# Two-part fp32 weights: the low part formed by an accumulating DMA in place of a GpSimd subtraction

## The chip, the cores and the metric

One core of one Trainium2 chip runs the whole program. The metric is the device time of one execution in microseconds (us). Median, lowest and highest of several runs are given.

## What is computed

Three transformer-like layers over 528 tokens (16 meta tokens and 512 of the input), model width 1024, all in float32: a differential attention layer, a latent attention layer with 16 heads, a mixing layer (convolution and sliding-window attention), each followed by a gated MLP of inner width 2816. Nearly all the arithmetic is in products with weights. In short:

```
h = h + diff_attention(rms_norm(h)) @ w_o
h = h + (silu(conv(xn @ w_in_a)) * (xn @ w_in_b)) @ w_out        # conv_ffn, three times in all
h = h + mla_attention(rms_norm(h @ w_dq) @ w_uq, shared latent k, v) @ w_o
x = x + (sigmoid(g_conv) * y_conv + sigmoid(g_attn) * y_attn) @ w_mix_out
return rms_norm(x)
```

## The kernel before

**Two-part products.** TensorE (PE) gets its operands in fp32r. Each operand is split into a high part (the fp32 value rounded to fp32r) and a low part (the value less its high part), and a product is made of three matmuls: `passes` does high x high (L797), weight high x activation low (L798) and weight low x activation high (L799).

**The weight stream.** All weights lie in HBM as one stream of 334 tiles ("halves") of 128 x 1024 fp32, 512 KB each, in the order in which they are used. Tile j goes through these steps:

1. SyncE (SP) loads it into raw buffer j % 4 of `w_raw` (`load_half`, L690). It waits on `lo_ready`, that is until the low part of tile j - 4 has been formed out of the same buffer.
2. ScalarE (ACT) writes the high part, `w_hi[:, ring(j), :]`, a copy of `w_raw` that rounds (`hi_part`, L2246; `hi_after`, L2254). It waits on `raw_loaded` and on `half_done`: PE must have finished tile j - 4, which had the same slot of `w_hi` and `w_lo`. Each of those has four slots.
3. GpSimd (POOL) writes the low part, `w_lo[:, ring(j), :] = w_raw - w_hi`, in four instructions of 128 x 256 (`lo_part`, L731), and then counts `lo_ready` up.
4. PE waits once per tile on `lo_ready` and runs 8 blocks of 128 x 128 with their three matmuls, on 528 tokens in two chunks of 264 (48 matmuls), on 516 in two of 258, or on 512 in one chunk (24 matmuls; 18 where the last group of an MLP has 6 blocks only).

```
def hi_part(j, i=0, stride=4):
    act.wait_ge(raw_loaded[j % 4], 16 * (j // 4 + 1) + 4 * stride * i)
    wait(act, half_done, j - 3 + stride * i)
    A.activation(w_hi[:, ring(j), :], w_raw[:, j % 4, :], ACT.Copy).then_inc(hi_ready, 1)
```

ACT issues `hi_part(j + 3)` at about the time at which PE begins tile j, among its other work (activations, squares, exponentials), in an order written out by hand.

**Down phases.** Six times (first tiles 56, 80, 148, 172, 282 and 306, 8 tiles each), the down projection of an MLP is done in a fast form with seven products for a pair of tiles, 28 in all. Its weights are "chunks" of 128 x 512: their sums come from DVE (VectorE), their high parts from ACT (`hi_chunk`, L2263), their low parts from POOL (`lo_chunk`, L751) and for two of seven from DVE. The three tiles behind such a phase have their high parts written in the phase, by `hi_after` (L2254), which waits until PE has used up the chunks in the slot.

**Other stages named below.** In the second attention (`head_b`) ACT copies and exponentiates (L2522, L2529) with a few `hi_part` calls between heads. In the last group of the second MLP (`last_residual1`, tiles 192 to 199) a tile has 18 matmuls, and ACT writes `x_hi` and two squares for each tile (L2363, L2367, L2368) beside its high part.

Of the kernel before, what the change touches and what calls it, by code (L numbers as in the profile page):

```python
# [47 lines left out]
KKV = 2  # L48
# [84 lines left out]
C_A11, C_S1, C_S2, C_A12, C_S3, C_S4, C_A22 = range(7)  # L133
CHUNK = HW // 2
SUM_AT = {C_S3: 0, C_S4: 1}
SUM_BANK = {C_S1: 6, C_S2: 7}
# [11 lines left out]
def chunk_slot(d, p, c):  # L148

    return (2 * ring(d.j) + 7 * p + c) % 8  # L150


# [94 lines left out]
def program(nc, x_t, stream, params, positions, out):  # L247
    tabs_dram = nc.inline_tensor(rotary_tables(), "rotary_tables").ap()
    consts_dram = nc.inline_tensor(shape_constants(), "shape_constants").ap()
    with ExitStack() as ctx:  # L250
# [158 lines left out]
        hi_ready = sem("hi_ready")  # L409
        lo_ready = sem("lo_ready")  # L410
        first_hi_done = sem("first_hi_done")
        first_lo_done = sem("first_lo_done")
# [223 lines left out]
        def hi_at(d, p, c):  # L636

            return (hi_ready, d.j + 2 * p + 2) if c == C_A22 else (chunk_hi, 24 * d.s + 6 * p + c + 1)

        def lo_at(d, p, c):  # L640

            if c == C_A22:
                return lo_ready, d.j + 2 * p + 2
# [42 lines left out]
        def _(sp):  # L686
            def load_half(j, i=0):

                wait(sp, lo_ready, j - 3 + 4 * i)
                sp.dma_start(w_raw[:, j % 4, :], stream[j + 4 * i]).then_inc(raw_loaded[j % 4], 16)  # L690

            for j in range(4):
# [3 lines left out]
                if j == 2:  # L696
                    load_half(1)
            for j in range(2, 4):
                load_half(j)
            with sp.Fori(0, HALVES // 4 - 1) as i:  # L700
                for j in range(4, 8):
                    load_half(j, i)
            for j in range(HALVES // 4 * 4, HALVES):
                load_half(j)
# [19 lines left out]
        def _(pool):  # L724
            def lo_part(j, i=0, ordered=True):
                pool.wait_ge(hi_ready, j + 1 + 4 * i)
                if ordered:
                    wait(pool, half_done, j - 3 + 4 * i)
                for c in range(0, HW, HW // LO_CUTS):
                    cols = slice(c, c + HW // LO_CUTS)  # L730
                    last = nc.gpsimd.tensor_tensor(w_lo[:, ring(j), cols], w_raw[:, j % 4, cols],  # L731
                                                   w_hi[:, ring(j), cols].bitcast(F32), ALU.subtract)
                last.then_inc(lo_ready, 1)

            def lo_parts(j, end):

                with pool.Fori(0, (end - j) // 4) as i:
                    for m in range(4):
                        lo_part(j + m, i)
                for m in range(j + (end - j) // 4 * 4, end):  # L740
                    lo_part(m)

# [29 lines left out]
            for d in DOWNS.values():  # L772
# [8 lines left out]
                for j in range(d.j + KD, begun):  # L781
                    lo_part(j, 0, False)
            lo_parts(begun, HALVES)
# [9 lines left out]
        def _(pe):  # L793
# [19 lines left out]
            def pair_blocks(j, tl, m, n, blocks, xh, xl, T, ready, b0=0, b1=KD):  # L813

                bank, t0, width = chunks(T)[n]
                if not n and not b0:
                    pe.wait_ge(lo_ready, j + m + 1)
                    wait(pe, tile_taken, tl + m - 1)
# [141 lines left out]
            def last_tiles(j, tl, blocks):  # L960

                for n in range(2):
                    for m in range(WHOLE, KD):
                        if n == 0:
                            pe.wait_ge(lo_ready, j + m + 1)
                        elif m < WHOLE + 2:
# [10 lines left out]
            def latent_blocks(m, b0, b1):  # L977

                if not b0:
                    pe.wait_ge(lo_ready, J_DD + m + 1)  # L980
                    pe.wait_ge(tile_taken, TL_DD + m - 1)
# [9 lines left out]
            def attention_blocks(m, b0, b1):  # L991

                j = J_AO + m // 2
                if not b0:
                    pe.wait_ge(lo_ready, j + 1)
                    pe.wait_ge(tile_taken, TL_AO + m - 1)
# [29 lines left out]
            def piece_a(hd, p, summed=None):  # L1026
# [9 lines left out]
                for k in range(KD):  # L1036
                    b = KD * m + k
                    if not c and (k == 0 or b % 6 == 0):
                        pe.wait_ge(lo_ready, J_A + 4 * hd + b // 6 + 1)
                    last = passes(ps[:, bank, 0:CH], J_A + b // 6, b % 6, x_hi, x_lo, k,  # L1040
# [100 lines left out]
            def piece_b(piece):  # L1141

                kind, j = piece[0], J_P + half_of(piece)
                wait(pe, piece_taken, PIECES.index(piece))
                pe.wait_ge(lo_ready, j + 1)
                pe.wait_ge(x_ready, X_CKV + (KKV if kind == "k" else KKV + KQ))
# [181 lines left out]

            pe.wait_ge(lo_ready, J_B + KKV)
            pe.wait_ge(x_ready, X_CKV + KKV)  # L1330
# [80 lines left out]
        def _(dve):  # L1411
# [606 lines left out]
            query_low(6), query_low(7)  # L2018
            dve.wait_ge(lo_ready, J_DD + 3)
            hi_k, lo_k = [w[:, ring(J_DD + 2), :].rearrange("p (b n) -> p b n", b=KD)[:, :, NOPE:QB].bitcast(F32)  # L2020
# [211 lines left out]
        def _(act):  # L2232
# [4 lines left out]
            def log_exp_tables():  # L2237
                A.preload_act_table_set("natural_log_exp_and_others")

            def hi_part(j, i=0, stride=4):  # L2240

# [3 lines left out]
                wait(act, half_done, j - 3 + stride * i)  # L2245
                A.activation(w_hi[:, ring(j), :], w_raw[:, j % 4, :], ACT.Copy).then_inc(hi_ready, 1)  # L2246

            def hi_after(d, m):
# [4 lines left out]
                act.wait_ge(*free_at(d, 7 * FAST_PAIRS + 2 * m + 1))  # L2253
                A.activation(w_hi[:, ring(j), :], w_raw[:, j % 4, :], ACT.Copy).then_inc(hi_ready, 1)  # L2254

# [592 lines left out]
```

## Time and profile before

| | |
|---|---|
| median of 3 runs | 2035.09 us (2034.62 to 2036.34) |
| span of the profiled execution | 2033.9 us |
| the profiled execution's own time | not listed apart; the median is 1.2 us above the span |
| granted TensorE clock, mean | 0.999 |
| busy: PE / PEld / DVE / ACT / POOL | 2016.7 / 1805.5 / 1318.0 / 852.1 / 1162.8 us |
| DMA | 183.06 MB, mean 90 GB/s |

The span runs from the first to the last instruction of one profiled execution. PE is matmuls, PEld its weight loads, which overlap them. A matmul's recorded end is modelled, and neighbouring matmuls overlap in the records, so a busy PE is read by its count of matmuls in a stretch as well.

### The profile page before, as it was taken

Reading aid. Unit: us, or ns where it says so; the run is one execution under the profiler, and the core shown is the slowest. Engines: PE = TensorE matmul, PEld = TensorE weight load, DVE = VectorE, ACT = ScalarE, POOL = GpSimd, SP = SyncE. Lnnn points to the kernel's source line nnn. Section 1 sums busy time; section 2 is a strip of 40 time slices with the busy share of each in tenths; the row PEclk is TensorE's granted clock in tenths of the full one; section 3 lists DMA queues with packets and bytes.
Section 4 is the critical chain, followed back from the end, with each engine's and each line's share of the span. In section 5 each row is a group of like instructions: output and inputs, shape, how many; then the busy total and the mean of one; then the engine's idle time right before and its main releaser. Section 6 shows DMA issues by size and latency. Waiting matters only on the chain.

```text
span 2033.9 us, 37421 instructions
## 1 busy us (share of the span) xinstructions
PE 2016.7 (99%) x13376; PEld 1805.5 (89%) x13376; DVE 1318.0 (65%) x2199; ACT 852.1 (42%) x1499; POOL 1162.8 (57%) x1395
## 2 busy tenths in 40 slices
PE   9999999999999999999999999999999999999998
PEld 8889899999999988899999998777788888988987
DVE  7677757857746768856857768865512447857654
ACT  5444534432423477724432425344422234433433
POOL 6544356676666612146576767744445457666755
PEclk9999999999999999999999999999999999999999
DMA  5222122132233311122232233322222222232322
GB/s 189 74 73 82 53 83 93 63 125 93 74 121 108 105 32 43 33 89 84 72 125 96 97 98 104 107 81 83 83 93 93 93 84 93 83 124 83 125 83 83
DMA packets 51986, 183.06 MB, mean 90 GB/s; under 512 B 5648, under 2 KB 7824, under 8 KB 51856
## 3 DMA queue, kind: packets, MB, share of 16 engines
q1 hardware_dynamic: 50304, 178.87, 26.8%
q10 hardware_dynamic: 1552, 2.42, 0.4%
q8 instruction: 87, 1.43, 0.3%
q14 instruction: 43, 0.35, 0.1%
HBM read 179.17 MB, written 2.10 MB: 89 GB/s over the span
## 4 chain that ended last, share of the span: by engine, by line
PE 95%; DVE 2%; issue 1%; ACT 1%; DMA 1%; POOL 1%; SPq 0%; DVEq 0%; ACTq 0%
PE ps L797 25%; PE ps L798 25%; PE ps L799 24%; PE ps L921 3%; PE ps L922 3%; PE ps L923 3%; PE ps L1170 2%; PE ps L1187 1%; PE ps L1080 1%; PE ps L1180 1%; PE ps L1111 1%; DMA w_raw<-stream 1%; PE ps L1095 1%; PE ps L869 1%; POOL w_lo L751 1%
## 5 line engine op out<-in xcount | busy, mean ns | idle before, releaser
L731 POOL TENSOR_TENSOR w_lo<-w_raw,w_hi 128x256 fp32r<-128x256 f32 x1140 | 961.3, 876 | 752.0 <-ACT w_hi L2246 742.1
L797 PE MATMUL ps<-x_hi,w_hi 128*128 128x264 f32 (+2 forms) x2504 | 824.2, 329 | 0.6 <-POOL w_lo L762 0.6
L798 PE MATMUL ps<-x_lo,w_hi 128*128 128x264 f32 (+2 forms) x2504 | 814.8, 325 | 0.0
L799 PE MATMUL ps<-x_hi,w_lo 128*128 128x264 f32 (+2 forms) x2504 | 813.5, 325 | 0.0
L797 PEld LDWEIGHTS ps<-x_hi,w_hi 128*128 128x128 f32 x2504 | 471.9, 188 | 50.5 <-issue 5.4
L798 PEld LDWEIGHTS ps<-x_lo,w_hi 128*128 128x128 f32 x2504 | 471.5, 188 | 41.9 <-issue 0.2
L799 PEld LDWEIGHTS ps<-x_hi,w_lo 128*128 128x128 f32 x2504 | 472.0, 189 | 39.4
L2246 ACT ACTIVATE w_hi<-w_raw 128x1024 fp32r<-128x1024 f32 x267 | 278.1, 1049 | 68.2 <-PE ps L799 52.5
L797 PE MATMUL ps<-g_hi,w_hi 128*128 128x264 f32 (+3 forms) x648 | 208.2, 321 | 1.0 <-DVE g_lo L1905 1.0
L798 PE MATMUL ps<-g_lo,w_hi 128*128 128x264 f32 (+3 forms) x648 | 206.2, 318 | 0.0
L799 PE MATMUL ps<-g_hi,w_lo 128*128 128x264 f32 (+3 forms) x648 | 205.9, 318 | 0.0
L2383 ACT ACTIVATE scratch<-scratch,par 128x512 f32<-128x512 f32 (+1 forms) x66 | 54.2, 821 | 342.1 <-DVE scratch L1630 342.1
L751 POOL TENSOR_TENSOR w_lo<-w_raw,w_hi 128x256 fp32r<-128x256 f32 x144 | 126.4, 905 | 74.6 <-ACT w_hi L2263 74.2
L797 PEld LDWEIGHTS ps<-g_hi,w_hi 128*128 128x128 f32 x648 | 122.1, 188 | 11.7 <-DVE g_lo L1905 1.4
L798 PEld LDWEIGHTS ps<-g_lo,w_hi 128*128 128x128 f32 x648 | 122.1, 188 | 9.2
L799 PEld LDWEIGHTS ps<-g_hi,w_lo 128*128 128x128 f32 x648 | 122.2, 189 | 8.6
L921 PE MATMUL ps<-g_hi,w_hi 128*128 128x256 f32 (+1 forms) x384 | 108.3, 282 | 1.6 <-DVE h L1556 1.6
L2180 DVE TENSOR_TENSOR scratch<-ps,acc 128x512 f32<-128x512 f32 x46 | 31.8, 691 | 120.3 <-PE ps L799 120.3
L922 PE MATMUL ps<-g_lo,w_hi 128*128 128x256 f32 (+1 forms) x384 | 108.5, 283 | 0.0
L923 PE MATMUL ps<-g_hi,w_lo 128*128 128x256 f32 (+1 forms) x384 | 108.3, 282 | 0.0
L1636 DVE SCALAR_TENSOR_TENSOR scratch<-scratch,par 128x512 f32<-128x512 f32 (+1 forms) x66 | 53.9, 817 | 70.9 <-ACT scratch L2383 70.9
L1644 DVE TENSOR_TENSOR scratch<-ps,r 128x512 f32<-128x512 f32 (+1 forms) x66 | 46.0, 696 | 77.5 <-PE ps L799 77.4
(278 smaller groups left out, 3050.3 us busy)
## 6 DMA issues: line engine op xcount, KB each, us to landing
w_raw<-stream SPq DMA_DIRECT2D x334, 512.0 KB, 3.5
h<-x_t SPq DMA_DIRECT2D x4, 528.0 KB, 6.9
out_t<-h SPq DMA_DIRECT2D x6, 256.0 KB, 2.3
scratch<-rotary_tables ACTq DMA_DIRECT2D x4, 264.0 KB, 5.5
out_t<-h ACTq DMA_DIRECT2D x2, 256.0 KB, 2.5
par<-params ACTq DMA_DIRECT2D x1, 342.0 KB, 4.7
scratch<-positions ACTq DMA_DIRECT2D x1, 256.0 KB, 2.6
cst<-shape_constants ACTq DMA_DIRECT2D x1, 193.0 KB, 6.2
```

Source lines behind the costliest of these rows:

```text
L731: last = nc.gpsimd.tensor_tensor(w_lo[:, ring(j), cols], w_raw[:, j % 4, cols], w_hi[:, ring(j), cols].bitcast(F32), ALU.subtract)
L751: last = nc.gpsimd.tensor_tensor(chunks_lo[:, slot, cols], src[:, cols], chunks_hi[:, slot, cols].bitcast(F32), ALU.subtract)
L797: nc.tensor.matmul(out_ap, w_hi[:, s, c], xh[:, k, cols], start=first, stop=False)
L798: nc.tensor.matmul(out_ap, w_hi[:, s, c], xl[:, k, cols], start=False, stop=False)
L799: return nc.tensor.matmul(out_ap, w_lo[:, s, c], xh[:, k, cols], start=False, stop=last)
L921: nc.tensor.matmul(out_ap, wh, xh, start=opens and q == 0, stop=False, skip_group_check=True)
L922: nc.tensor.matmul(out_ap, wh, xl, start=False, stop=False, skip_group_check=True)
L923: last = nc.tensor.matmul(out_ap, wl, xh, start=False, stop=q == 3, skip_group_check=True)
L1636: V.scalar_tensor_tensor(conv[:, 0:Tn], a_pad[:, c0 + 1:c0 + 1 + Tn], tap(1), conv[:, 0:Tn], ALU.mult, ALU.add).then_inc(conv_step, 1)
L1644: V.tensor_tensor(cut(b_val[:, 0:Tn], Tn), result(j + 1, Tn), cut(r[:, c0:T], Tn), ALU.mult).then_inc(tile_taken, 1)
L2246: A.activation(w_hi[:, ring(j), :], w_raw[:, j % 4, :], ACT.Copy).then_inc(hi_ready, 1)
L2383: A.activation(conv[:, 0:Tn], a_pad[:, T - Tn:T], ACT.Identity, bias=par[:, bass.ds(b + 2 * i, 1)], scale=par[:, bass.ds(o + 2 * i, 1)]).t ...
```

## The change

Tiles 0 to 3 and all chunks stay as they are. For each of the other 282 tiles (334 less 4, less 48 in the down phases):

- ACT, right behind the high part, writes a second time from `w_raw`, with scale -1, into `w_lo`: the negated high part. Only then does it count `hi_ready` up (`split_half`).
- POOL issues a DMA in place of its four subtractions: it adds `w_raw` (as the source) onto `w_lo` (as the destination), element by element, in SBUF (`add_raw`). The DMA counts one of four new semaphores, `lo_added[ring(j)]`.
- Whoever waited for the low part (PE before a tile, SP before the load of tile j + 4, DVE once at the rope weights) waits on that semaphore (`lo_part_at`).
- The loops of SP's loads and POOL's low parts are written out, with no loop instruction.

```
-            def lo_part(j, i=0, ordered=True):
-                pool.wait_ge(hi_ready, j + 1 + 4 * i)
-                if ordered:
-                    wait(pool, half_done, j - 3 + 4 * i)
+            def add_raw(j):
+
+                pool.wait_ge(hi_ready, j + 1)
+                nc.gpsimd.dma_start(w_lo[:, ring(j), :].bitcast(F32), w_raw[:, j % 4, :], accum_op=ALU.add
+                                    ).then_inc(lo_added[ring(j)], 16)
+
+            def lo_part(j):
+                pool.wait_ge(hi_ready, j + 1)
...
+            def load_half(j):
+
+                if j >= 4:
+                    sp.wait_ge(*lo_part_at(j - 4))
+                sp.dma_start(w_raw[:, j % 4, :], stream[j]).then_inc(raw_loaded[j % 4], 16)
...
+        def lo_part_at(j, i=0):
+
+            if j < ADDED_FROM:
+                return lo_ready, j + 1
+            if pair_of(j):
+                d, p = pair_of(j)
+                return lo_ready, ADDED_FROM + KD * d.s + 2 * p + 2
+            return lo_added[ring(j)], 16 * (added_before(j) + 1) + 16 * i
...
+            def split_half(j):
+
+                last = A.activation(w_hi[:, ring(j), :], w_raw[:, j % 4, :], ACT.Copy)
+                if j >= ADDED_FROM:
+                    last = A.activation(w_lo[:, ring(j), :], w_raw[:, j % 4, :], ACT.Copy, scale=-1.0)
+                last.then_inc(hi_ready, 1)
...
-                pe.wait_ge(lo_ready, j + 1 + 4 * i)
+                pe.wait_ge(*lo_part_at(j, i))
...
-                A.activation(w_hi[:, ring(j), :], w_raw[:, j % 4, :], ACT.Copy).then_inc(hi_ready, 1)
+                split_half(j)
```

How instructions move, on two engines. **GpSimd, from the first tile to the first down phase.** L762 and L731 are the subtractions of tile 0 and of the others, L737 and L244 the loop. Before:

```order
L762 ISA
L762 TENSOR_TENSOR w_lo<-w_raw,w_hi 128x256 x4
L731 TENSOR_TENSOR w_lo<-w_raw,w_hi 128x256 x12
L737 UNCONDITIONAL_BRANCH
L737 ISA
L244 REGISTER_ALU
L731 TENSOR_TENSOR w_lo<-w_raw,w_hi 128x256 x4
L726 REGISTER_ALU
L244 REGISTER_ALU
L731 TENSOR_TENSOR w_lo<-w_raw,w_hi 128x256 x4
```

And now (L780 and L752 are the subtractions, L745 the adding DMA, L769 the first chunk's):

```order
L780 ISA
L780 TENSOR_TENSOR w_lo<-w_raw,w_hi 128x256 x4
L752 TENSOR_TENSOR w_lo<-w_raw,w_hi 128x256 x12
L745 DMA w_lo<-w_raw 128x1024 x52
L769 TENSOR_TENSOR w_lo<-w_raw,w_hi 128x256 x4
L769 TENSOR_TENSOR w_lo<-scratch,w_hi 128x256 x4
```

Twelve subtractions (tiles 1 to 3) are kept, those of tiles 4 to 55 have become 52 DMA issues in a row.

**ScalarE in `last_residual1`.** L2246 is the high part, L2363 `x_hi`, L2367 and L2368 the squares. Before:

```order
L2246 ACTIVATE w_hi<-w_raw 128x1024
L2363 ACTIVATE x_hi<-h,small 128x512
L2367 ACTIVATE sq<-h 128x512
L2368 ACTIVATE scratch<-h,par 128x512
L2246 ACTIVATE w_hi<-w_raw 128x1024
L2363 ACTIVATE x_hi<-h,small 128x512
L2367 ACTIVATE sq<-h 128x512
```

And now (L2264 the high part, L2266 the negated one, L2392, L2396 and L2397 the other three):

```order
L2264 ACTIVATE w_hi<-w_raw 128x1024
L2266 ACTIVATE w_lo<-w_raw 128x1024
L2392 ACTIVATE x_hi<-h,small 128x512
L2396 ACTIVATE sq<-h 128x512
L2397 ACTIVATE scratch<-h,par 128x512
L2264 ACTIVATE w_hi<-w_raw 128x1024
L2266 ACTIVATE w_lo<-w_raw 128x1024
L2392 ACTIVATE x_hi<-h,small 128x512
L2396 ACTIVATE sq<-h 128x512
```

Each tile has one more pass of 128 x 1024 over ScalarE, ahead of the next tile's `x_hi`.

## Rows read from the trace of the kernel before

**Rows 1.** The page, parts 1 and 3: engines, and the loads' queue.

```profile
PE 2016.7 (99%) x13376; PEld 1805.5 (89%) x13376; DVE 1318.0 (65%) x2199; ACT 852.1 (42%) x1499; POOL 1162.8 (57%) x1395
...
q1 hardware_dynamic: 50304, 178.87, 26.8%
```

**Rows 2.** Waits of PE over the span: total us, times, longest.

```profile
PE ps L797 <- DVE g_lo L1905: 1.0, 2, 0.8
...
PE ps L797 <- POOL w_lo L762: 0.6, 1, 0.6
```

**Rows 3.** The page, part 5: GpSimd's subtractions and ScalarE's high parts.

```profile
L731 POOL TENSOR_TENSOR w_lo<-w_raw,w_hi 128x256 fp32r<-128x256 f32 x1140 | 961.3, 876 | 752.0 <-ACT w_hi L2246 742.1
...
L2246 ACT ACTIVATE w_hi<-w_raw 128x1024 fp32r<-128x1024 f32 x267 | 278.1, 1049 | 68.2 <-PE ps L799 52.5
```

**Rows 4.** Line L690, the loads of the weight stream: who waited, issue to landing.

```profile
  DVE ps L1524: 15.2, 6
  ACT w_hi L2263: 13.4, 6
...
DMA to landing us min/median/max: 3.2/3.5/11.6
```

**Rows 5.** Timeline of ScalarE at the end of the third down phase (start, us).

```profile
1033.10 1.05 ACT L2254 ACTIVATE w_hi<-w_raw 128x1024 fp32r<-128x1024 f32 x1
...
1035.92 1.05 ACT L2254 ACTIVATE w_hi<-w_raw 128x1024 fp32r<-128x1024 f32 x1
```

**Rows 6.** Timeline of PE there: its last chunk matmul, then the next tile.

```profile
1040.96 0.28 PE L923 MATMUL ps<-form_hi,w_lo 128*128 128x256 f32 x1
1041.08 0.28 PE L797 MATMUL ps<-x_hi,w_hi 128*128 128x258 f32 x1
```

**Rows 7.** Stretches: busy (instructions) of PE, PEld, DVE, ACT, POOL; clock, DMA, GB/s.

```profile
600.00:650.00 50.00, 50.00 (x413) 50.00 (x412) 26.56 (x34) 16.88 (x19) 30.46 (x37) 1.00 0.29 95
1247.51:1272.66 25.15, 25.15 (x109) 20.36 (x109) 22.53 (x25) 18.92 (x28) 22.82 (x22) 1.00 0.35 113
```

**Rows 8.** Timeline of ScalarE in the tiles of 18 matmuls.

```profile
1248.64 1.04 ACT L2246 ACTIVATE w_hi<-w_raw 128x1024 fp32r<-128x1024 f32 x1
1249.59 0.70 ACT L2363 ACTIVATE x_hi<-h,small 128x512 fp32r<-128x512 f32 x1
...
1251.34 1.04 ACT L2246 ACTIVATE w_hi<-w_raw 128x1024 fp32r<-128x1024 f32 x1
...
1256.63 0.72 ACT L2363 ACTIVATE x_hi<-h,small 128x512 fp32r<-128x512 f32 x1 [1.39 <-DVE h L1680]
```

**Rows 9.** Timeline of PE there: the first matmul of tile 196.

```profile
1255.70 0.40 PE L797 MATMUL ps<-g_hi,w_hi 128*128 128x512 f32 x1
```

**Rows 10.** Timeline of ScalarE in the second attention.

```profile
770.47 1.06 ACT L2246 ACTIVATE w_hi<-w_raw 128x1024 fp32r<-128x1024 f32 x1
771.44 1.17 ACT L2529 ACTIVATE scratch<-ps 128x640 f32<-128x640 f32 x2
772.50 0.70 ACT L2522 ACTIVATE scratch<-ps,small 128x528 f32<-128x528 f32 x1
```

**Rows 11.** Second attention: high parts, a wait of PE, the stretch (as in 7).

```profile
L2246 ACT ACTIVATE w_hi<-w_raw x9: 1039/1057/1061, 728.2 to 848.6; 128x1024 fp32r<-128x1024 f32 x9
...
PE ps L1187 <- ACT scratch L2522: 0.3, 1, 0.3
700.00:870.00 170.00, 168.07 (x1371) 143.71 (x1371) 126.31 (x388) 120.66 (x300) 34.23 (x45) 1.00 0.12 38
```

**Rows 12.** Lines L1447 and L1905: DVE durations, ns min/median/max.

```profile
L1447 DVE TENSOR_TENSOR g_lo<-scratch,g_hi x76: 691/1107/1133, 311.7 to 1993.5; 128x512 fp32r<-128x512 f32 x42, 128x528 fp32r<-128x528 f32 x14, 128x516 fp32r<-128x516 f32 x8, 128x528 f32 x6
L1905 DVE TENSOR_TENSOR g_lo<-scratch,g_hi x8: 691/699/1122, 104.8 to 255.8; - x4, 128x528 fp32r<-128x528 f32 x4
```

**Rows 13.** Timeline of DVE before the last block of the first tile pair.

```profile
255.78 1.12 DVE L1905 TENSOR_TENSOR g_lo<-scratch,g_hi 128x528 fp32r<-128x528 f32 x1
```

More of the change, by code:

```diff
@@ L134 @@
 CHUNK = HW // 2
+ADDED_FROM = 4
 SUM_AT = {C_S3: 0, C_S4: 1}
@@ L150, in chunk_slot, with pair_of, added_before @@
     return (2 * ring(d.j) + 7 * p + c) % 8
+def pair_of(j):
+    return next(((d, (j - d.j) // 2) for d in DOWNS.values() if d.j <= j < d.j + KD), None)
+def added_before(j):
+    return len([k for k in range(ADDED_FROM, j) if not pair_of(k) and ring(k) == ring(j)])
 def after_down(j):
@@ L410, in program @@
         lo_ready = sem("lo_ready")
+        lo_added = [sem(f"lo_added{i}") for i in range(4)]
         first_hi_done = sem("first_hi_done")
@@ L686, in _ @@
         def _(sp):
-            def load_half(j, i=0):
-                wait(sp, lo_ready, j - 3 + 4 * i)
-                sp.dma_start(w_raw[:, j % 4, :], stream[j + 4 * i]).then_inc(raw_loaded[j % 4], 16)
+            def load_half(j):
+                if j >= 4:
+                    sp.wait_ge(*lo_part_at(j - 4))
+                sp.dma_start(w_raw[:, j % 4, :], stream[j]).then_inc(raw_loaded[j % 4], 16)
             for j in range(4):
@@ L697, in _ @@
                     load_half(1)
[L698 to L703, printed above, removed]
+            for j in range(2, HALVES):
                 load_half(j)
@@ L735, in lo_parts @@
             def lo_parts(j, end):
[L737 to L741, printed above, removed]
+                for m in range(j, end):
+                    add_raw(m)
             def lo_chunk(d, p, c):
@@ L781, in _ @@
                 for j in range(d.j + KD, begun):
-                    lo_part(j, 0, False)
+                    add_raw(j)
             lo_parts(begun, HALVES)
@@ L816, in pair_blocks @@
                 if not n and not b0:
-                    pe.wait_ge(lo_ready, j + m + 1)
+                    pe.wait_ge(*lo_part_at(j + m))
                     wait(pe, tile_taken, tl + m - 1)
@@ L964, in last_tiles @@
                         if n == 0:
-                            pe.wait_ge(lo_ready, j + m + 1)
+                            pe.wait_ge(*lo_part_at(j + m))
                         elif m < WHOLE + 2:
@@ L979, in latent_blocks @@
                 if not b0:
-                    pe.wait_ge(lo_ready, J_DD + m + 1)
+                    pe.wait_ge(*lo_part_at(J_DD + m))
                     pe.wait_ge(tile_taken, TL_DD + m - 1)
@@ L994, in attention_blocks @@
                 if not b0:
-                    pe.wait_ge(lo_ready, j + 1)
+                    pe.wait_ge(*lo_part_at(j))
                     pe.wait_ge(tile_taken, TL_AO + m - 1)
@@ L1038, in piece_a @@
                     if not c and (k == 0 or b % 6 == 0):
-                        pe.wait_ge(lo_ready, J_A + 4 * hd + b // 6 + 1)
+                        if isinstance(hd, int):
+                            pe.wait_ge(*lo_part_at(J_A + 4 * hd + b // 6))
+                        else:
+                            pe.wait_ge(lo_added[b // 6], 16 * hd)
                     last = passes(ps[:, bank, 0:CH], J_A + b // 6, b % 6, x_hi, x_lo, k,
@@ L1144, in piece_b @@
                 wait(pe, piece_taken, PIECES.index(piece))
-                pe.wait_ge(lo_ready, j + 1)
+                pe.wait_ge(*lo_part_at(j))
                 pe.wait_ge(x_ready, X_CKV + (KKV if kind == "k" else KKV + KQ))
@@ L1327, in _ @@
                     norm_sum(ACC[N_KV] + 1, T1)
-            pe.wait_ge(lo_ready, J_B + KKV)
+            for j in range(J_B, J_B + KKV):
+                pe.wait_ge(*lo_part_at(j))
             pe.wait_ge(x_ready, X_CKV + KKV)
@@ L2253, in hi_after @@
                 act.wait_ge(*free_at(d, 7 * FAST_PAIRS + 2 * m + 1))
-                A.activation(w_hi[:, ring(j), :], w_raw[:, j % 4, :], ACT.Copy).then_inc(hi_ready, 1)
+                split_half(j)
             def hi_chunk(d, p, c):
```

4 lines of the change are left out of this document (2 added, 2 removed).

## The prediction

> **What bounds the kernel now.** I read the page's busy shares first: PE is busy 2016.7 us of a span of 2033.9 us [rows 1]. So all waits of PE together are 17.2 us, and no change of the other engines can win more than that. Then the waits of PE: only 0.6 us, once, were put down to a low part of GpSimd, and that was tile 0, which the change leaves alone [rows 2]. GpSimd, which loses its work here, was itself waiting: 752 us of idle time before its subtractions, 742 of them for ScalarE's high part [rows 3]. Its 57% is thus not on the path. The question is only whether what takes its place stays off the path too.
>
> **GpSimd's subtractions.** 282 tiles x 4 = 1128 of the 1140 instructions of L731 go, 1128/1140 x 961.3 = 951 us of busy time [rows 3]. PE did not wait for them: worth nothing by themselves. GpSimd keeps the chunks and gets 282 DMA issues. Behind an issue that waits for a high part there stand in its queue only the next tiles' issues or the chunks, which need later high parts anyway.
>
> **ScalarE's second pass.** 282 x 1.05 us = 296 us more, taking the high part's own mean for a pass of the same shape [rows 3]; ScalarE goes from 852 to about 1150 us. I price it in three places.
>
> *Ordinary tiles*: 413 matmuls in 50 us at 48 a tile are 5.8 us a tile, ScalarE busy 16.9 of 50 us [rows 7]. With 8.6 more passes it is at 26 of 50. Hidden: 0.
>
> *Tiles of 18 matmuls*: six of them take 25.15 us [rows 7], 4.19 us each. ScalarE's turn is high part, `x_hi` and two squares, 2.70 us from one high part to the next where it does not wait, and 1.39 us of wait where it does [rows 8]. 2.70 + 1.05 = 3.75 is still below 4.19: 0, though only just.
>
> *Second attention*: ScalarE is busy 120.7 of 170 us, and PE has only 1.9 us idle [rows 11]. Nine high parts fall in it [rows 11], some between copies and exponentials without a gap, as at 770.47 [rows 10]. PE already waits 0.3 us for such an exponential there [rows 11]. The bounds are 0 and 9 x 1.05 = 9.4 us. I take 1.5 us: one whole pass where PE already waits, and half of one for all other places, since elsewhere PE has always enough queued. It is nearer to the lower bound because PE was never starved by eight of the nine.
>
> **The adding DMA.** The trace has none, so its latency X, from ScalarE's count to its landing, is bounded from both sides. The nearest row is a load of the same 512 KB from HBM: 3.2 us at the fastest, 3.5 in the median, 11.6 at the longest [rows 4]. The add cannot well be below 3.2. Above, three full passes over the bytes, one after another (read the source, read the destination, write), would be 3 x 3.5 = 10.5. For its use of the engines: the loads' queue took 26.8% of the span, 545 us, for 178.87 MB [rows 1], which is 1.6 us for each 512 KB. I take X = 3.5 + 1.6 (one more read) + 0.2 for a busy queue = 5.3 us, nearest to the measured transfer, as nothing says that the passes can't overlap.
>
> The Trainium skill (DMA: Bandwidth & Descriptors, Anatomy of one DMA) puts a DMA that GpSimd issues at about 2 us plus its bytes at 436 GB/s. By that X would be an estimated 3.2 us, or 4.4 with both reads, and the term of tile 196 below would be 0, the sum 1.1.
>
> How much can X be? Where a high part is early, much. The tightest places that I found are these. *Behind a down phase*: the high part of tile 156 ends at 1033.10 + 1.05 = 1034.15, PE begins the tile at 1041.08 [rows 5, 6]. Less the second pass, 5.9 us are left for X. There are six such places (the first two have 0.3 us more). *Tile 196*, in the group of 18 matmuls: its high part ends at 1249.68, and PE starts it at 1255.70 [rows 8, 9]; 4.97 us are left. With X = 5.3 PE waits 0.3 us there, and nothing behind a down phase. The next tiles of that group get up to 2 x 1.05 us of ScalarE's delay, but had more room. Cost: +0.3 us; at 3.2 us it is 0.
>
> The next load into the raw buffer now starts after 1.05 + 5.3 us in place of about 4 x 0.88 = 3.5, so 2.9 us later. The loads' own row shows that only chunk work ever waited for a load, behind the chunks' subtractions, which stay; L2246 is not among the waiters [rows 4]. Price 0.
>
> **DVE.** An instruction of the same shape on L1447 lasts 691 or 1107 ns, on L1905 691 or 1122 [rows 12], and the long ones stand beside GpSimd's work. With that gone DVE gains tens of us off the path. On it, I find one: the `g_lo` at 255.78, 1.12 us [rows 13], for which PE waits (1.0 us in two waits [rows 2]). 1.12 - 0.70 = -0.4 us.
>
> The Trainium skill (SBUF — State Buffer, Who interferes with whom) says that a DVE instruction with two SBUF inputs contends with a GpSimd instruction that reads SBUF, for a port pair held for the whole instruction. The trace agrees: 691 against 1107 ns. By the same section the pair also speaks against this change: GpSimd can't write the descriptors of its DMAs while DVE holds the pair in a 2-port mode. That is the fourth rival.
>
> **Sum.** 1.5 + 0.3 - 0.4 = +1.4 us on the profiled span of 2033.9, which lies 1.2 us below the median of the runs shown. On the median: 2035.1 + 1.4 = **2036.5 us**. The likeliest case's own range is 2033 to 2041: the attention's term from 0 to 6, X from 3.2 to 5.9, DVE's gain up to 2. A measurement here can tell about 0.2% (4 us) from no change.
>
> **Rivals.**
>
> 1. *The add is slow, but keeps up* (X from 6.5 to 10.5). For: nothing in the trace excludes it, and the bound is far. At X = 8.1 each of six down phases ends in a wait of 8.1 - 5.9 = 2.2 us, 13 together; tile 196 and its neighbours 3; about as much as the down phases again, 10, at some ten tiles in the MLPs that have up to two us more room. +26: 2062 us. It decides from X = 5.9 on. 13%.
> 2. *The adds cannot keep up.* A tile lasts 5.8 us, and its load takes 1.6 of the DMA engines' time; the add may take 4.2. Three passes of 1.6 would be 4.9, in all 6.5: 0.7 to 1.0 us for each of some 230 tiles, about +190, 2225 us. Against: it needs the add at a third of the load's rate. 8%.
> 3. *ScalarE becomes the bound* in the second attention, at nearly its upper bound: +8, 2043 us. Against: 71% + 6% busy. 4%.
> 4. *DVE holds back GpSimd's issues.* Each late by up to one DVE instruction, 1.1 us: X = 6.4, so six waits of 0.5 us and 1.4 at tile 196, with the attention's 1.5: +5 or 6, 2041 us. For: DVE is busy 27 of 50 us in ordinary tiles [rows 7]; against: it needs the longest instruction at just those seven places. 6%.
> 5. *Faster*: DVE's shorter instructions shorten waits that the records hide, in the two attentions, by a third of the 17.2 us of idle time: about -5, 2030 us. Against: only 2 of PE's waits [rows 2] name an instruction that GpSimd stretched. 7%.
>
> **How the numbers follow.** The forecast case has 62%; in a fifth of it (12%) the attention's term and X together pass 4 us. Slower by over 0.2%: 12 + 13 + 8 + 4 + 6 = 43%. Faster by over 0.2%: 7%. Within 0.2%: 50%. The range of 8 in 10, 2031 to 2062, holds the forecast case, rivals 3 and 4, half of rivals 1 and 5, and leaves out rival 2.
>
> **What the profile of the changed kernel would show.** GpSimd busy some 200 us and DVE below 1260; ScalarE about 1150. The DMAs `w_lo<-w_raw` 4.5 to 6 us from issue to landing: over 6.5 is rival 1, and then PE's waits name them behind the down phases. DMA's busy share in ordinary tiles about 0.6: near 1 is rival 2, with fewer than 413 matmuls in 50 us. L1447's median at 0.70 us. PE waits for ScalarE in the second attention about 1 us, not 8. The forecast is wrong if PE's busy-free time grows past 22 us, or falls below 13.

## The result and the profile after

The changed kernel takes 2045.74 us in the median of 4 runs (2043.84 to 2048.5), beside 2034.86 us (2034.35 to 2036.34, 4 runs) for the kernel before on the same chip: a ratio of 1.0055, 95% interval 1.0041 to 1.0069. It is slower, by 10.9 us or 0.55%: little, but clear of the noise. The four runs spread more than the kernel before does, and their mean granted clock goes with the time: 0.999 with 2043.84, 0.998 with 2045.1 and 2046.39, 0.997 with 2048.5. The profiled execution is that last one; its span, 2046.7 us, is 12.8 us above the span of before.

The page of the kernel after, busy shares and DMA queues; they answer to [rows 1]:

```profile
PE 2022.0 (99%) x13376; PEld 1806.8 (88%) x13376; DVE 1152.2 (56%) x2199; ACT 1114.5 (54%) x1781; POOL 458.2 (22%) x549
...
q0 software_dynamic: 40608, 147.87, 39.9%
q1 hardware_dynamic: 50304, 178.87, 25.8%
```

PE is idle for 24.7 us in place of 17.2. GpSimd is down from 1162.8 to 458.2 us, DVE from 1318.0 to 1152.2, ScalarE up to 1114.5. The new queue, q0, holds the adds: 39.9% of 2046.7 us by 282 adds is 2.90 us of the 16 DMA engines for each. A load of the same 512 KB takes 25.8% of 2046.7 by 334, with the q1 queue taken as loads alone, 1.58 us.

The page's groups of the adding DMA and ScalarE's second pass, after:

```profile
L745 POOL DMA_DIRECT2D w_lo<-w_raw x282 | 245.6, 871 | 1440.4 <-ACT w_lo L2266 1406.2
...
L2266 ACT ACTIVATE w_lo<-w_raw 128x1024 fp32r<-128x1024 f32 x282 | 294.2, 1043 | 0.0
```

Waits of PE over the span, after (total us, times, longest):

```profile
PE ps L815 <- DMA w_lo<-w_raw: 6.7, 7, 1.9
PE ps L1208 <- ACT scratch L2551: 1.6, 4, 0.9
PE ps L1201 <- DVE scratch L1861: 1.1, 1, 1.1
```

Before, no wait of PE named a low part behind tile 0 [rows 2]. Now seven do, 6.7 us. The line of the adds and the line of the loads say how long the transfers take, after:

```profile
L745 POOL DMA_DIRECT2D w_lo<-w_raw x282: 850/859/1144, 24.2 to 2021.0; - x141
...
DMA to landing us min/median/max: 4.5/5.6/9.5
```

```profile
L712 SPq DMA_DIRECT2D w_raw<-stream x334: 327/328/655, 1.2 to 2010.3; - x167
...
DMA to landing us min/median/max: 3.3/4.3/12.0
```

The loads' median went from 3.5 us [rows 4] to 4.3. For the adds, the landings in the trace less the ends of ScalarE's passes give the prediction's X: 4.77 us at the least, 5.97 in the median, 7.4 for the slowest tenth, 9.77 at the most.

**Where the 12.8 us lie.** The starts of the 13376 matmuls of both traces, one by one, show every step by which the kernel after falls behind or catches up (us of the kernel before):

| place | step |
|---|---|
| start; `g_lo` at 256.95; down phases at 417.3 and 552.8; 707.7 | -0.6, -0.4, -0.7, -0.9, -0.4 |
| first tile behind down phases 1 to 6: tiles 64, 88, 156, 180, 290, 314 | +0.3, +1.1, +0.5, +0.9, +0.3, +2.1 |
| second attention, 710 to 838 | +1.5 |
| tile 196 (1255.70) | +2.1 |
| matmuls at half clock behind tile 196 and behind tile 314 | +1.6, +1.6 |
| last four tiles, 2007 to 2014 | +1.7 |
| behind the last matmul | +0.9 |
| smaller steps | +1.2 |

The 0.9 us at the end are GpSimd's. Its last instruction, a DRAIN, starts 1.69 us behind the last matmul in both traces. It lasts 1.51 us before and 6.26 us after, and the program ends just behind it. In `e_tight` below, where the last four tiles have no add, it lasts 4.87 us and the end comes as early as before.

Stretches of the kernel after (columns as in [rows 7]): ordinary tiles, the end of the third down phase, tile 196 and what follows it, the end of the last down phase and what follows it.

```profile
600.00:650.00 50.00, 50.00 (x413) 50.00 (x412) 23.29 (x35) 25.51 (x29) 7.88 (x10) 1.00 0.79 188
1036.00:1040.00 4.00, 4.00 (x36) 4.00 (x36) 0.94 (x2) 3.14 (x4) 1.73 (x2) 1.00 1.00 312
1040.00:1044.00 4.00, 3.71 (x31) 3.51 (x30) 1.20 (x3) 3.16 (x4) 0.86 (x1) 1.00 1.07 211
1255.00:1260.00 5.00, 3.07 (x15) 2.15 (x13) 3.67 (x6) 5.00 (x7) 0.86 (x1) 1.00 1.00 223
1259.90:1264.50 4.60, 4.52 (x13) 3.57 (x14) 1.02 (x2) 3.84 (x6) 1.33 (x2) 0.63 1.05 264
...
1929.00:1932.00 3.00, 1.18 (x11) 0.97 (x9) 0.92 (x2) 2.27 (x3) 0.86 (x1) 1.00 1.07 210
1932.00:1937.00 5.00, 4.92 (x15) 3.88 (x16) 0.00 (x0) 0.22 (x1) 0.86 (x1) 0.66 1.05 240
```

The ordinary tiles still make their 413 matmuls in 50 us: the adds there are hidden. But in the stretches above where PE stands still the DMA share is 1.00 or above: the 16 engines are full. And twice the granted clock falls, right behind a wait. Timeline of PE at tile 196, after:

```profile
1257.66 0.39 PE L817 MATMUL ps<-g_hi,w_lo 128*128 128x512 f32 x1
1259.98 0.50 PE L815 MATMUL ps<-g_hi,w_hi 128*128 128x512 f32 x1 [1.93 <-DMA w_lo<-w_raw]
1260.31 0.53 PE L816 MATMUL ps<-g_lo,w_hi 128*128 128x512 f32 x1
1260.64 0.63 PE L817 MATMUL ps<-g_hi,w_lo 128*128 128x512 f32 x1
1261.07 0.63 PE L815 MATMUL ps<-g_hi,w_hi 128*128 128x512 f32 x1
```

After 1.93 us of idle time the matmuls start 0.43 us apart, not 0.23. The trace's clock record says 0.5 (the 1.2 GHz level in place of 2.4) for 3.41 us, at each of the two places, which costs PE 1.6 us each.

### The profile page after: what moved, and what is told of

Its sections match the earlier page's. It is cut to its first block, busy times and chain, and to the rows that moved or that the text cites. A ratio compares the mean times of both kernels' runs of the same rounds, so it can differ in the third digit from the quotient of the medians.

```text
span 2046.7 us, 35082 instructions
## 1 busy us (share of the span) xinstructions
PE 2022.0 (99%) x13376; PEld 1806.8 (88%) x13376; DVE 1152.2 (56%) x2199; ACT 1114.5 (54%) x1781; POOL 458.2 (22%) x549
## 3 DMA queue, kind: packets, MB, share of 16 engines
q0 software_dynamic: 40608, 147.87, 39.9%
q1 hardware_dynamic: 50304, 178.87, 25.8%
## 4 chain that ended last, share of the span: by engine, by line
PE 92%; ACT 3%; DMA 3%; issue 1%; DVE 1%; ACTq 0%; DVEq 0%
PE ps L815 24%; PE ps L816 24%; PE ps L817 24%; PE ps L939 3%; PE ps L940 3%; PE ps L941 3%; DMA w_lo<-w_raw 2%; PE ps L1191 1%; PE ps L1101 1%; PE ps L1208 1%; PE ps L1132 1%; PE ps L1201 1%; ACT w_hi L2264 1%; ACT w_lo L2266 1%; PE ps L1116 1%
## 5 line engine op out<-in xcount | busy, mean ns | idle before, releaser
L745 POOL DMA_DIRECT2D w_lo<-w_raw x282 | 245.6, 871 | 1440.4 <-ACT w_lo L2266 1406.2
L2264 ACT ACTIVATE w_hi<-w_raw 128x1024 fp32r<-128x1024 f32 x285 | 298.4, 1047 | 47.5 <-PE ps L817 33.6
L2266 ACT ACTIVATE w_lo<-w_raw 128x1024 fp32r<-128x1024 f32 x282 | 294.2, 1043 | 0.0
L769 POOL TENSOR_TENSOR w_lo<-w_raw,w_hi 128x256 fp32r<-128x256 f32 x144 | 124.9, 895 | 91.6 <-ACT w_hi L2292 91.6
L1652 DVE TENSOR_TENSOR scratch<-ps,r 128x528 f32<-128x528 f32 (+2 forms) x66 | 46.1, 698 | 128.8 <-PE ps L817 118.2
```

Of the source, the lines that this page charges most:

```text
L745: nc.gpsimd.dma_start(w_lo[:, ring(j), :].bitcast(F32), w_raw[:, j % 4, :], accum_op=ALU.add).then_inc(lo_added[ring(j)], 16)
L769: last = nc.gpsimd.tensor_tensor(chunks_lo[:, slot, cols], src[:, cols], chunks_hi[:, slot, cols].bitcast(F32), ALU.subtract)
L1652: V.tensor_tensor(cut(a_pad[:, 2:2 + T], T), result(j, T), cut(r[:, 0:T], T), ALU.mult).then_inc(tile_taken, 1)
L2264: last = A.activation(w_hi[:, ring(j), :], w_raw[:, j % 4, :], ACT.Copy)
L2266: last = A.activation(w_lo[:, ring(j), :], w_raw[:, j % 4, :], ACT.Copy, scale=-1.0)
```

## The experiments

Each set of kernels has runs of the kernel before beside it, on the same chip: 2034.88 us (29 runs) for `e_pass_only`, `e_none`, `e_tight` and `e_tight_att`, 2034.42 (15 runs) for `e_copy`, `e_group18`, `e_down8` and `e_first`, 2034.93 (27 runs) for the last three. Differences are taken against these.

### 1. ScalarE's second pass alone, and no low parts at all

`e_pass_only` is the kernel before with the pass added; GpSimd still subtracts, and overwrites what the pass wrote:

```
-                A.activation(w_hi[:, ring(j), :], w_raw[:, j % 4, :], ACT.Copy).then_inc(hi_ready, 1)
+                last = A.activation(w_hi[:, ring(j), :], w_raw[:, j % 4, :], ACT.Copy)
+                if j >= 4:
+                    last = A.activation(w_lo[:, ring(j), :], w_raw[:, j % 4, :], ACT.Copy, scale=-1.0)
+                last.then_inc(hi_ready, 1)
```

> The kernel before, and ScalarE's second pass alone: it writes the negated high part into w_lo, which GpSimd's subtraction then overwrites as ever. Theory (late adds at a few tiles make the loss): +1 to +3 us, 2036 to 2038, mostly in the second attention. Rival (ScalarE's 296 us more are the loss): +8 to +11, 2043 to 2046.

2042.66 us (2041.38 to 2043.6, 5 runs), ratio 1.0037 [1.0024, 1.0050]: +7.8 us. The expectation was wrong, and the rival's +8 to +11 is nearer. But `e_copy` below has the same passes, without GpSimd's subtractions, and costs 3.0 us in all. So the 7.8 us can't be carried over to the change. The matmul starts put 1.7 us into the first attention and 5.3 into the second. PE's waits from 700 to 870 us of this kernel:

```profile
PE ps L1187 <- ACT scratch L2528: 1.9, 4, 0.9
PE ps L1180 <- DVE scratch L1839: 1.7, 1, 1.7
PE ps L1133 <- ACT scratch L2501: 1.3, 1, 1.3
```

By these waits the pass is dear where both a later ScalarE and a DVE that GpSimd still stretches stand before PE; no run tests that by itself. In the change the same stretch costs 1.5 us less the 0.4 gained at 707.7.

Two gains of the table stand in `e_pass_only` too, though GpSimd still subtracts there: -0.4 us at the `g_lo` and -0.7 at 417.3. The subtraction beside the `g_lo` now waits for the second pass and starts at 258.10, behind the `g_lo`, which takes 0.71 us from 257.42 on. At that place it is enough that GpSimd comes later.

`e_none` is the change with no pass and no add for ordinary tiles; PE multiplies with the high part in place of the low one (the low part of these tiles is left out):

```
-                if j >= ADDED_FROM:
+                if False:
...
-            return lo_added[ring(j)], 16 * (added_before(j) + 1) + 16 * i
+            return hi_ready, j + 1 + 4 * i
```

> Left out: the low part of the ordinary tiles (neither ScalarE's second pass nor an add nor a subtraction; PE multiplies by the high part in its place, so that its work is the same). It shows what GpSimd's subtractions cost the others. Theory: DVE's instructions on the path get shorter, as at the third pairs of the first two down phases, 1 to 2.5 us faster than before, 2032.5 to 2034. Rival (nobody on the path ever waited on them): within 0.5 us of before.

2031.79 us in the median of 11 runs (a twelfth took 6531.5 us and is left out), ratio 0.9986 [0.9977, 0.9995]: 3.1 us faster than before, a little more than the 1 to 2.5 expected. This bounds what the absence of GpSimd's subtractions is worth: the steps of -0.4, -0.7 and -0.9 us of the table are in it, and -0.4 at 707 us in the second attention.

### 2. GpSimd's subtraction kept where there is little room

`e_tight` takes a few tiles out of the change: the six first ones behind the down phases, 195 to 201, and the last four. `e_tight_att` takes out those of the second attention too. `e_group18` and `e_down8` do one group each:

```
+SUBTRACTED = [64, 88, 156, 180, 290, 314] + list(range(195, 202)) + list(range(330, 334))          # e_tight
+SUBTRACTED = [64, 88, 156, 180, 290, 314] + list(range(117, 126)) + list(range(195, 202)) + list(range(330, 334))  # e_tight_att
+SUBTRACTED = list(range(195, 202))                                                                  # e_group18
+SUBTRACTED = [64, 88, 156, 180, 290, 314]                                                           # e_down8
...
-                    add_raw(j)
+                    lo_part(j) if j in SUBTRACTED else add_raw(j)
...
-                if j >= ADDED_FROM:
+                if j >= ADDED_FROM and j not in SUBTRACTED:
```

> The change, but GpSimd's subtraction (and one pass of ScalarE) is kept for 17 tiles: the first behind each down phase, 195 to 201 and 330 to 333. Theory: the 6.7 us of waits on late adds and the 3 us of slow clock behind the two long ones go, 2035 to 2037. Rival (the doubled DMA traffic slows the kernel everywhere): 2041 or more.

> As e_tight, and also the nine tiles 117 to 125, whose high parts fall into the second attention, keep the subtraction, so that ScalarE's second pass is gone there. Theory: another 1 to 1.6 us, 2033.5 to 2035.5. Rival (ScalarE's pass costs nothing there): as e_tight.

> The change, but tiles 195 to 201 (the group of 18 matmuls a tile and the two behind it) keep GpSimd's subtraction and have no second pass. Theory (tile 196 alone costs 2.1 us of wait and 1.4 us of slow clock behind it, its neighbours under 1): 3.5 to 4.5 us faster than the change, 2041.3 to 2042.3 us. Rival (the wait moves to the next tile with an add, as rivals of a queue that is late would have it): under 1.5 us faster, above 2044.

> The change, but the six tiles that PE uses first behind a down phase (64, 88, 156, 180, 290, 314) keep GpSimd's subtraction. Theory (1.1, 0.5, 0.9, 0.3 and 2.1 us of wait by the two traces, and 1.6 us of slow clock behind the last): 5.5 to 7 us faster than the change, 2038.7 to 2040.2 us. Rival (the tiles next to them then wait instead, as they are written in the same phase and their adds stand in the same queue): under 3 us faster, above 2042.7.

| kernel | median us (runs) | over before | ratio, interval |
|---|---|---|---|
| the change | 2045.74 (4) | +10.9 | 1.0055 [1.0041, 1.0069] |
| `e_tight` | 2036.13 (11) | +1.3 | 1.0005 [0.9997, 1.0014] |
| `e_tight_att` | 2032.60 (11) | -2.3 | 0.9989 [0.9981, 0.9998] |
| `e_group18` | 2042.18 (5) | +7.8 | 1.0038 [1.0025, 1.0052] |
| `e_down8` | 2041.94 (5) | +7.5 | 1.0037 [1.0023, 1.0050] |

With 17 of 282 tiles on the old path 9.6 of the 10.9 us are gone; with 26, all of it, and the kernel is 2.3 us faster than before. The place of the loss is shown. `e_tight` fell in its range; `e_tight_att` came out 0.9 us below its own. `e_group18` lies in its range of times, but against its own runs of before it won 3.1 us, less than the 3.5 to 4.5 expected. `e_down8` won 3.4 us where 5.5 to 7 were expected: between theory and rival. Its matmul starts show that the waits behind the down phases are gone and that tile 196 still costs 2.2 us and the half clock behind it 1.5 (its mean clock is 0.998 in all five runs), but a new step of 0.7 us stands at 933.6, which `e_tight` has as well (0.95 us; a wait for DVE). And I had taken the steps from the slowest of the change's four runs, with two falls of the clock, and subtracted them from the median. `e_tight_att` is 3.5 us faster than `e_tight`, not 1.5. The attention gives 1.5 of them. The rest are two steps of `e_tight` outside the attention: the one at 933.6, and 0.8 us at 1688.8, with a wait of 0.6 for an add. Such small steps come and go from kernel to kernel; why is open.

### 3. The same DMA without the addition

```
-                nc.gpsimd.dma_start(w_lo[:, ring(j), :].bitcast(F32), w_raw[:, j % 4, :], accum_op=ALU.add
-                                    ).then_inc(lo_added[ring(j)], 16)
+                nc.gpsimd.dma_start(w_lo[:, ring(j), :].bitcast(F32), w_raw[:, j % 4, :]).then_inc(lo_added[ring(j)], 16)
```

> The change, but the DMA of each ordinary tile copies the raw tile onto w_lo instead of adding it: the low part is replaced by the raw tile, everything else (ScalarE's second pass, the waits, the order) is as in the change. Theory (the accumulation makes the DMA slow: one more read, and 2.9 us of the DMA engines in place of 1.6 for a load): landing after issue falls from 5.6 us to 3.5 to 4 in the median, the queue's engine time to about 1.6 us each, PE's waits for w_lo go but for some tenths, and the clock doesn't fall: what is left is the attention's 1.5 us, 2035 to 2038 us. Rival (the latency is that of a DMA that GpSimd issues, whatever it does): landing stays over 5 us and the time within 3 us of the change's, 2043 to 2048.

2037.38 us (11 runs), ratio 1.0014 [1.0005, 1.0023]. The page and the line of the DMA, `e_copy`:

```profile
q0 software_dynamic: 40608, 147.87, 18.6%
...
L745 POOL DMA_DIRECT2D w_lo<-w_raw x282: 527/527/770, 23.9 to 2011.4; - x141
...
DMA to landing us min/median/max: 2.8/3.1/8.2
```

A copy takes 18.6% of 2035.8 by 282, 1.34 us of the engines. The addition costs 1.56 us more of them, 1.7 us more from issue to landing at the fastest (4.5 against 2.8), and 0.33 us more of GpSimd for each issue. Without it 7.9 of the 10.9 us go. The landing is still shorter than my 3.5 to 4 us. The theory held; the rival (a latency of GpSimd's queue as such) falls. What is left is the attention (the matmul starts give +1.5 there again), 1.3 us behind the second down phase and 0.5 behind the fourth. At the second, tile 88's copy landed 7.2 us after its issue: in company the copy is slow too.

### 4. The add issued 1.05 us earlier

ScalarE writes the negated part first and counts a semaphore for it; PE and SP wait for the high part as well:

```
-                last = A.activation(w_hi[:, ring(j), :], w_raw[:, j % 4, :], ACT.Copy)
                 if j >= ADDED_FROM:
-                    last = A.activation(w_lo[:, ring(j), :], w_raw[:, j % 4, :], ACT.Copy, scale=-1.0)
-                last.then_inc(hi_ready, 1)
+                    A.activation(w_lo[:, ring(j), :], w_raw[:, j % 4, :], ACT.Copy, scale=-1.0).then_inc(negated, 1)
+                A.activation(w_hi[:, ring(j), :], w_raw[:, j % 4, :], ACT.Copy).then_inc(hi_ready, 1)
```

> The change, but ScalarE writes the negated part first, from w_raw with its own rounding, and counts a semaphore of its own; the add is issued on that, the high part is written while the DMA runs. Theory (what costs is the add's latency on PE's path): the add starts 1.05 us earlier, each of the some seven waits of 0.3 to 2.1 us is 1.0 us shorter or gone, and none reaches 2 us, so the clock doesn't fall either: 5 to 8 us faster than the change, 2037.5 to 2041 us; the attention's 1.5 us stays. Rival (ScalarE's 1.05 us is the cost, not the DMA's): the same within 2 us, 2044 to 2048.

2048.62 us (2047.09 to 2050.46, 5 runs), ratio 1.0072 [1.0059, 1.0086]: 14.2 us over before, 3.3 us more than the change. Both theory and rival were wrong. At tile 196 the theory did hold: 0.5 us of wait in place of 2.1, and the clock stays. But behind the third down phase PE now stands for 2.2 us. Its timeline there, and a stretch of it, `e_first`:

```profile
1044.15 0.36 PE L822 MATMUL ps<-x_hi,w_hi 128*128 128x258 f32 x1 [2.22 <-ACT w_hi L2274]
```

```profile
1040.00:1044.00 4.00, 1.93 (x17) 1.72 (x15) 1.28 (x3) 3.23 (x4) 1.55 (x2) 1.00 1.09 231
```

The profile names the high part, but that was done at 1035.8. PE has two waits in a row here, and the second is for the add: by the records it was issued at 1035.13 and landed at 1044.06, 8.9 us later. In the change it was issued at 1036.00 and landed at 1042.09, 6.1 us later. What differs is the company. Timeline of SP and of GpSimd there, in the change:

```profile
1034.64 0.80 SPq L712 DMA_DIRECT2D w_raw<-stream  x2
```

```profile
1036.00 0.87 POOL L745 DMA_DIRECT2D w_lo<-w_raw  x1 [1.38 <-ACT w_lo L2266]
```

The last chunks of a down phase free two raw buffers at once, so two loads start 1.4 and 1.0 us before the first add. Two loads and an add are 2 x 1.58 + 2.90 = 6.1 us of the full engines, about what that add took; section 5 tests it. In `e_first` the loads left at 1034.89 and 1035.26, on both sides of the add, and the next add behind it took 8.6 us: the earlier start bought nothing. The trace's packet records show the add standing behind the loads. Its first packet moved 5.0 us after its issue; in the change that was 2.6 us, and where an add is alone it is 1.4. Until then the packets are the loads', and these take 5 us, in the change 3.3. Why they are slower there isn't shown. `e_first` also has three waits inside the down phases, 0.6 to 0.7 us each, for DVE or ScalarE; what makes them stays open.

### 5. The loads beside the adds taken away

`e_small_behind` shortens the loads of tiles 66 and 67, 90 and 91, and so on (those two loads, behind each down phase); `e_small_loads` shortens those of all ordinary tiles:

```
+AFTER_DOWN = [j + 10 + i for j in (56, 80, 148, 172, 282, 306) for i in range(2)]
...
-                sp.dma_start(w_raw[:, j % 4, :], stream[j]).then_inc(raw_loaded[j % 4], 16)
+                cols = slice(0, 128 if j in AFTER_DOWN else HW)      # e_small_loads: if j >= 4 and not pair_of(j)
+                sp.dma_start(w_raw[:, j % 4, cols], stream[j][:, cols]).then_inc(raw_loaded[j % 4], 16)
```

> The change, but the loads of two tiles behind each down phase (the third and fourth ordinary tile, whose loads are issued just ahead of the first add there) bring 128 of 1024 columns only; the other columns of these 12 tiles keep older weights. Theory (behind a down phase the add isn't slow by itself: it shares the DMA engines with these two loads, 2 x 1.6 + 2.9 us of engine time in a row, DMA share 1.0): the first adds behind the down phases land 5 to 5.5 us after ScalarE's count in place of 6.3 to 8.0, PE's waits there (1.1, 0.5, 0.9, 0.3, 2.1 us) and the slow clock behind the last go, those at tiles 196 and 330 on stay: 5.5 to 7 us faster than the change, 2038.7 to 2040.2 us. Rival (these adds are slow through GpSimd's issue or ScalarE's port, whatever the engines do): within 2 us of the change, 2043.7 to 2047.

> The change, but every load of an ordinary tile from the fifth on brings 128 of 1024 columns only (the rest keeps older weights); the chunks' tiles are loaded whole. Theory (alone on the DMA engines an add takes 4.8 us from ScalarE's count; all above that is the loads' and the other adds' doing): median 4.8 to 5.0 us in place of 6.0, the longest under 7, nearly no wait of PE for a low part (tile 196 has 4.97 us of room), no slow clock; the attention's 1.5 us stays: 2034 to 2037 us. Rival (the adds collide with each other or with the engines' SBUF accesses, not with loads): the median stays above 5.7 us and the time above 2041.

`e_small_behind`: 2040.24 us (11 runs), ratio 1.0026 [1.0017, 1.0036]: +5.3 us, so 5.6 less than the change, just at the edge of the theory's range and outside the rival's. `e_small_loads`: 2037.96 us (11 runs), ratio 1.0013 [1.0004, 1.0022], +3.0 us. The line of the adds in `e_small_loads`:

```profile
L746 POOL DMA_DIRECT2D w_lo<-w_raw x282: 850/859/1142, 24.0 to 2010.6; - x141
...
DMA to landing us min/median/max: 4.5/4.6/7.3
```

In `e_small_behind` the first adds behind the second to fifth down phase land 4.8 to 4.9 us after ScalarE's pass in place of 7.3, 6.4, 6.9 and 6.3 (expected 5 to 5.5), the one behind the last 6.3 in place of 8.0; the step there shrinks from 2.1 to 0.4 us, the others go. In `e_small_loads` X is 4.93 us in the median (in the change 5.97) and the waits for low parts are 1.5 us. It came out 1 us above the theory's 2034 to 2037, with the longest X at 7.6 us against "under 7": some of the delay is not the loads'. Behind the last down phase X is 6.3 us in both kernels. There a packet of 16 KB of the instruction queue (q8) takes 0.98 us of an engine while the add is under way, as it does in the change; that it is the cause isn't shown.

The last four tiles cost 1.7 us in the change, and as much in each of these two kernels. This is no crowding. The add of the last tile, 333, has X = 4.78 us in all three, as little as any add. What is short there is the room. The high part of tile 333 and PE's start on it, before:

```profile
2008.61 1.05 ACT L2246 ACTIVATE w_hi<-w_raw 128x1024 fp32r<-128x1024 f32 x1
```

```profile
2013.67 0.39 PE L797 MATMUL ps<-g_hi,w_hi 128*128 128x256 f32 x1
```

And its add and PE's start on it, after:

```profile
2020.96 0.86 POOL L745 DMA_DIRECT2D w_lo<-w_raw  x1 [2.83 <-ACT w_lo L2266]
```

```profile
2025.49 0.39 PE L815 MATMUL ps<-g_hi,w_hi 128*128 128x256 f32 x1 [0.72 <-DMA w_lo<-w_raw]
```

Less the second pass the room is 2013.67 - 2009.66 - 1.05 = 2.96 us, and 4.78 - 2.96 = 1.8. In `e_copy` X is 3.12 us at this tile, and the last four tiles cost 0.1 us. In `e_first` the add has 1 us more, and they cost 0.9.

A wait alone doesn't bring the clock down. In `e_small_behind` PE waits as long at tile 196 as in the change. Its timeline and a stretch behind it:

```profile
1256.54 0.50 PE L819 MATMUL ps<-g_hi,w_hi 128*128 128x512 f32 x1 [2.01 <-DMA w_lo<-w_raw]
```

```profile
1257.00:1261.00 4.00, 4.00 (x19) 3.25 (x18) 0.75 (x1) 3.23 (x5) 1.22 (x2) 1.00 1.05 267
```

2.01 us of idle time, and the clock stays at 1.00. So it does behind 2.22 us in `e_first` and the longest wait of `e_group18`, 2.2 us, while 1.90 and 1.93 in the change and 2.1 in `e_down8` were followed by a fall.

### 6. Both remedies together

`e_first_tight` is `e_tight_att` with the negated part first.

> GpSimd's subtraction kept for all tight tiles (64, 88, 156, 180, 290, 314, 117 to 125, 195 to 201, 330 to 333), and the negated part written first for the others. Theory (the order of ScalarE's two passes only mattered where PE waits for an add; with these gone it does nothing): 2032 to 2034 us, within 1 us of the same kernel with the high part first (2032.6). Rival (writing the negated part first costs by itself, as in the down phases of the run before, where three new waits of 0.7 to 0.9 us for DVE stood): 2035 us or more.

2034.11 us (11 runs), ratio 0.9994 [0.9985, 1.0003]: between the theory's range and the rival's, and 1.5 us above `e_tight_att`. The order of the two passes is not quite free even there: a down-phase step of 0.9 us at 1782.39 is back.

## Why the prediction missed

The forecast case, 2036.5 us with 2033 to 2041 of its own, did not come true: +1.4 us were forecast and +10.9 measured. The time fell into the wide range only because that reached toward the first rival, at 2062; part of that is luck. By its steps:

- **GpSimd's subtractions, worth nothing on the path**: held as to PE, which never waited for them. But see DVE.
- **Second pass, ordinary tiles and the 18-matmul tiles from 192 on, 0**: held. No wait names the high part or `x_hi`, and `e_copy`, which has all 282 passes, shows no loss at tile 196.
- **Second pass, second attention, +1.5**: measured +1.5 in the change (the gain at 707.7 apart) and +1.5 in `e_copy`. PE's waits for ScalarE there are 1.6 us, as forecast about 1. The size hangs on DVE, though: with GpSimd still at work the same passes cost 5.3 us there. I had seen both halves (the pass, and L1447's 1.1 us beside GpSimd) and not that they meet in this stage.
- **X = 5.3 us**: this step failed, not through its middle but through its being one number. An undisturbed add takes 4.8, less than I took, and the median 6.0. At the places that decide it was 6.5, 7.3, 6.4, 6.9, 6.3 and 8.0 us behind the six down phases, where 5.9 was the room (0.3 more at the first two), and 7.1 at tile 196, where 4.97 was. 7.1 - 4.97 = 2.1 is just the wait measured. The arithmetic of the room was right; "0.2 for a busy queue" was the mis-sized term. The prices for it stood in the prediction: 1.6 us of the engines for a load, and up to 4.2 for an add. That the last chunks set two loads free just before the first add did not. I counted the engines' time for the average tile (rival 2) and not for the stretch in which the tightest adds run. The trace of the kernel before showed the burst, with a DMA share of 0.93 (columns as in [rows 7]):

```profile
1036.00:1040.00 4.00, 4.00 (x36) 4.00 (x35) 1.41 (x3) 2.04 (x3) 4.00 (x6) 1.00 0.93 342
```

- **Loads 2.9 us later, 0**: right as to waits for loads: other engines waited 28.9 us for them before [rows 4], chunks nearly all, and 22.3 now, 0.8 of it for an ordinary tile's high part. But "later" brought loads into the time of the next add: with the loads cut short, tile 196's X fell from 7.1 to 4.8 us. This is the other half of the same miss.
- **Tile 196, +0.3**: 2.1, and the clock's 1.6 behind it.
- **The clock**: no step of the prediction had it. Two falls, 3.2 us of the profiled run; as one fall takes 0.5 x 3.41 us of the mean clock, 0.0008, the two runs at 0.998 probably have one each. Only the profiled run has a trace to show it.
- **The last tiles, no term**: +1.7. Tile 333, with 2.96 us of room, is tighter than any place on the prediction's list and was missing from it. With the prediction's own X of 5.3 us it would have cost 2.3.
- **The end of the program, no term**: +0.9, GpSimd's longer DRAIN.
- **DVE, -0.4**: measured -0.4 at that `g_lo`; the two down phases gave 1.6 more, which I had not priced. Two of the three came in `e_pass_only` as well, with GpSimd at work but later. `e_none` bounds the whole at -3.1.

**Rivals.** The first (a slow add, waits behind the down phases, decided from 5.9 us on) is what happened, with its place and its threshold, at 7 to 8 us of waits and not 26: it had the add slow by itself, and it is slow only in company. The second fell: ordinary tiles keep their pace, and the last ones lack room, not engines. The third fell. The fourth (DVE delays the issues) falls: 275 of the 282 issues start 0.29 us after ScalarE's pass, the others behind other work in GpSimd's queue, and an issue lasts 0.85 to 1.14 us. The fifth was real, 3.1 us, but smaller than what stood against it.

**Checks in the profile.** DVE below 1260 (1152), ScalarE about 1150 (1114), landing of 4.5 to 6 us in the median (5.6), L1447's shape at 0.70 (0.693), PE's idle time above 22 us (24.7) as the sign of a wrong forecast: these came. GpSimd is at 458 us, not 200: what it keeps is 213 us, as forecast, and to that each issue adds 0.87 us, 246 in all. DMA's share in ordinary tiles is 0.79, not 0.6, since an add takes 2.9 us of the engines.

**The rules set against the trace.** The copy of `e_copy` landed 3.1 us after its issue, the add 4.5 us at the fastest. By the Trainium skill (DMA: Bandwidth & Descriptors, Anatomy of one DMA: about 2 us for a DMA that GpSimd issues, plus its bytes at 436 GB/s) it would be an estimated 3.2 us; for the copy the trace agrees. The add's 4.5 us is 1.3 above that, and near the 4.4 that the prediction worked out with both reads; the measurement decides.

The engines' time of an add is 2.90 us, of the copy 1.34: a factor of 2.2. The Trainium skill (Collectives: The Full Stack, The bandwidth ceiling: the fold count and why AG ≠ RS ≠ AR) says of adding transfers that they read two sources and so push twice the traffic of a copy on the reading side; the trace agrees nearly. Of my two readings of "one more read", it is the engines' time and not only the latency that had to be doubled.

## What to carry to other kernels

List every place with little room, the last tile too. Price a transfer by the load of the DMA engines in the stretch where it is tight, not by its latency alone and not by the average: ask which transfers are set free just before it, add up the engines' time of all of them, and compare that sum with the room. A cheap path that is hidden for 90% of the tiles needs a second path for the rest; here 26 of 282 tiles on the old one turned +10.9 us into -2.3. And when a change takes load off one engine and puts it on another, test the two halves apart: each alone may cost or give several times what it does in company.

## What the runs showed of the hardware

- An accumulating DMA from SBUF to SBUF over 512 KB takes 2.90 us of the 16 engines; the same DMA without the addition 1.34, a load from HBM 1.58. From issue to landing they take 4.5 and 2.8 us at the fastest. GpSimd is busy for 0.86 and 0.53 us with one issue.
- A transfer can stand behind others on the DMA engines: an add issued 0.9 us earlier, between two loads, landed 2 us later. Its first packet moved 5.0 us after issue, where it was 2.6 us behind both loads and 1.4 alone.
- GpSimd's DRAIN at the end took 6.26 us with adds up to the last tile, 4.87 where the last four tiles had no add, and 1.51 without any add.
- The granted clock fell to 0.5 for 3.41 us behind waits of about 2 us, and 1.6 us were lost each time; but not behind every such wait (three of the six named above), and by their mean clocks (0.999, 0.998, 0.997) the same kernel's runs seem to have had none, one or two falls. What decides it stays open.
